# A decoder layer on eight cores: order of the projections, one weight tile more in a freed region, taps moved, parameters on another queue, memory's load and squares reordered

**Trace summary.** One profiled execution on the slowest core, in us unless ns is written; L12 is line 12 of the kernel. 1 busy time (PEld: TensorE's weight loads), 2 busy tenths in 40 slices (PEclk: granted clock), 3 DMA queues, 4 the chain that ended last, 5 costly groups with the idle time before them and its releaser, 6 DMA issues.

```text
span 580.5 us, 7149 instructions; the slowest of 8 cores (575.0 to 580.5 us)
## 1 busy us (share of the span) xinstructions
PE 566.9 (98%) x3074; PEld 410.1 (71%) x3074; DVE 256.7 (44%) x328; ACT 173.8 (30%) x229; POOL 82.7 (14%) x53
## 2 busy tenths in 40 slices
PE   7999999999999999999999999999999899999996
PEld 7887888888888888888888888637777336653332
DVE  3936655454443444444443443874862332121110
ACT  5734421231222321231223321763234132130011
POOL 0000699950000000000000000004640000000000
PEclk9999999999999999999999999999999989999999
DMA  8997322322321321322221321599539999999992
GB/s 222 313 341 247 116 97 72 125 93 73 125 93 72 126 91 73 124 94 72 73 72 73 124 94 72 187 302 342 204 128 305 304 339 342 344 347 348 330 335 87
DMA packets 18048, 106.29 MB, mean 183 GB/s; under 512 B 1889, under 2 KB 3297, under 8 KB 6114
## 3 DMA queue, kind: packets, MB, share of 16 engines
q1 hardware_dynamic: 18016, 105.84, 53.4%
q10 hardware_dynamic: 2, 0.00, 0.0%
HBM read 105.58 MB, written 0.26 MB: 182 GB/s over the span
## 4 chain that ended last, share of the span: by engine, by line
PE 90%; DVE 4%; DMA 4%; ACT 1%; issue 1%; SPq 0%; DVEq 0%; ACTq 0%
PE bank L1287 22%; PE bank L1289 21%; PE bank L1288 21%; PE bank L1681 7%; PE bank L1295 4%; PE bank L1510 4%; PE bank L1695 3%; DMA mem_raw<-in_mem 3%; PE bank L1301 2%; PE bank L1658 1%; DMA w_raw<-in_weights 1%; PE bank L1637 1%; DVE n_lo L893 1%; DVE ss L1108 1%; PE bank L1395 1%
## 5 line engine op out<-in xcount | busy, mean ns | idle before, releaser
L1287 PE MATMUL bank<-n_hi,w_hi 128*128 128x512 f32 x352 | 138.1, 392 | 0.6 <-DVE up L915 0.6
L1288 PE MATMUL bank<-n_lo,w_hi 128*128 128x512 f32 x352 | 137.0, 389 | 0.0
L1289 PE MATMUL bank<-n_hi,w_lo 128*128 128x512 f32 x352 | 137.0, 389 | 0.0
L524 ACT ACTIVATE w_hi<-w_raw 128x2048 fp32r<-128x2048 f32 (+1 forms) x36 | 67.1, 1868 | 124.7 <-PE bank L1289 123.9
L872 DVE TENSOR_TENSOR w_lo<-w_raw,w_hi 128x2048 fp32r<-128x2048 f32 (+1 forms) x36 | 82.4, 2291 | 40.6 <-ACT w_hi L524 40.6
L1287 PEld LDWEIGHTS bank<-n_hi,w_hi 128*128 128x128 f32 x352 | 66.1, 188 | 16.4 <-issue 2.8
L1289 PEld LDWEIGHTS bank<-n_hi,w_lo 128*128 128x128 f32 x352 | 66.1, 188 | 13.9
L1288 PEld LDWEIGHTS bank<-n_lo,w_hi 128*128 128x128 f32 x352 | 66.1, 188 | 13.8 <-issue 0.2
L1287 PE MATMUL bank<-h_hi,w_hi 128*128 128x512 f32 x176 | 68.5, 389 | 0.0
L1288 PE MATMUL bank<-h_lo,w_hi 128*128 128x512 f32 x176 | 68.5, 389 | 0.0
L1289 PE MATMUL bank<-h_hi,w_lo 128*128 128x512 f32 x176 | 68.5, 389 | 0.0
(11 more groups left out here) (227 smaller groups left out, 575.7 us busy)
## 6 DMA issues: line engine op xcount, KB each, us to landing
w_raw<-in_weights SPq DMA_DIRECT2D x93, 1024.0 KB, 16.1
hT<-in_xT SPq DMA_DIRECT2D x8, 256.0 KB, 7.7
w_raw<-in_weights SPq DMA_DIRECT2D x8, 256.0 KB, 8.6
memT_raw<-in_memT SPq DMA_DIRECT2D x1, 1024.0 KB, 22.2
w_raw<-in_weights SPq DMA_DIRECT2D x2, 512.0 KB, 4.0
mem_raw<-in_mem SPq DMA_DIRECT2D x1, 1024.0 KB, 14.5
const<-in_constants SPq DMA_DIRECT2D x1, 352.5 KB, 13.2
u_rows<-in_final_gain SPq DMA_DIRECT2D x1, 256.0 KB, 11.3
```

The source lines that it names most:

```text
L524: act.activation(w_hi[HI_SLOT[n]][:, 0:w], w_raw[RAW_SLOT[n]][:, 0:w], ACT.Copy).then_inc(w_hi_act, 1)
L1287: pe.matmul(dst, w[0], x[0], start=first, stop=False)
L1288: pe.matmul(dst, w[0], x[1], start=False, stop=False)
L1289: return pe.matmul(dst, w[1], x[0], start=False, stop=last)
```

**Timings so far.**

| | before |
|---|---|
| time, median of 3 (lowest to highest) | 583.29 us (582.27 to 584.36) |
| the profiled execution's own time | 582.53 us |
| its span on the slowest core, core 7 | 580.5 us |
| spans of cores 1, 2, 5, 7 | 579.9, 580.0, 579.7, 580.5 us |
| spans of cores 0, 3, 4, 6 | 575.5, 575.2, 575.0, 575.3 us |
| TensorE busy | 566.9 us, 98% |
| VectorE, ScalarE, GpSimd busy | 256.7, 173.8, 82.7 us |
| loaded from memory | 105.58 MB |
| first product with weights begins | 9.66 us |
| parameters' issue on SyncE; first issue of x behind it | 0.72; 1.16 us |
| TensorE's wait for the diagonal before the spread | 0.2 us |
| TensorE's wait for the scaled attention output | 0.4 us |
| memory: issued, time to landing, core 7 | 448.8, 14.5 us |
| memory: issued, time to landing, core 0 | 447.9, 12.1 us |

**Computes.**

```python
h = x + 0.5 * swiglu_ffn(rms_norm(x, ffn1_norm), ffn1_w_gu, ffn1_w_down)      # FF = 2816
n = rms_norm(h, mix_norm)
a, g, q, k, v = split(n @ w_in)                  # conv 512 + 512, q 512, k 512, v 512
u = a * sigmoid(g)
u = silu(layer_norm(causal_depthwise_conv(u, conv_w, conv_b)))               # 31 taps
q, k = apply_rope(q), apply_rope(k)
o = differential_attention(q1, q2, k1, k2, v, lam)                           # 4 heads, 2 x 64
o = rms_norm(o, da_norm_g) * (1 - lambda_init)
h = h + concat([u, o]) @ w_out
h = h + memory_cross_attention(rms_norm(h, xattn_norm), rms_norm(mem, mem_norm),   # 256 tokens
                               w_xq, w_xkv, w_xo)
h = h + 0.5 * swiglu_ffn(rms_norm(h, ffn2_norm), ffn2_w_gu, ffn2_w_down)
y = rms_norm(h, final_norm)
```

**Modification.**

- Projections of one chunk go gate, query, value instead of query, gate, value. The low and high parts of the second key tile are made behind projection tile 4 instead of 1. The spread of the token norm and the scaling of the rotary tables come after the last projection tile.
- The products of windows and taps move: one buffer into the rows of the sums (`ss`, `sq`), one behind `aT`, one stays at the region's start. The upper 8 KB of the region of `up` and of the product `hf` then hold a weight tile from the time at which the queries are set until `xk` 3. `squares` and `o_r` move out of that region.
- The parameters are loaded on ScalarE's queue instead of SyncE's.
- The memory's load is issued ahead of one weight tile instead of behind it, and ScalarE squares the second half of the residual before it waits for the memory.
- The attention output is inverted and scaled in two halves.

```diff
-PROJECTED = [(k, kind) for k in range(DC) for kind in ("q", "conv_g", "conv_a")]
+PROJECTED = [(k, kind) for k in range(DC) for kind in ("conv_g", "q", "conv_a")]
...
+RAW_BUFFERS += [(AT["k", 0] + 0.5, AT["xk", 3])]
...
-    for tile, at in ((("k", 0), ("p", 0)), (("k", 1), ("p", 1)), (("v", 0), ("k", 0)), (("v", 1), ("v", 0))):
+    for tile, at in ((("k", 0), ("p", 0)), (("k", 1), ("p", 4)), (("v", 0), ("k", 0)), (("v", 1), ("v", 0))):
...
-        squares = at("squares", E + 6 * KB, [P, DC, OWN])
-        o_r, xp = at("o_r", E + 8 * KB, [P, HEADS, OWN]), at("xp", E + 8 * KB, [P, 2, M])
+        o_r, xp = at("o_r", E, [P, HEADS, OWN]), at("xp", E + 8 * KB, [P, 2, M])
...
+        squares_at = top[0]
         ss, sq = more("ss", [P, T]), more("sq", [P, T])
...
-        taps_at = [E + 8 * KB, E, E + 4 * KB]
+        taps_at = [squares_at, top[0] + 4 * KB + 4 * KB, E]
...
+        squares = at("squares", top[0], [P, DC, OWN])
         u_win = more("u_win", [P, CC, CW])
...
-        raw_at += [0, ..., H + 16 * KB, TR]
+        raw_at += [0, ..., H + 16 * KB, E + 4 * KB, TR]
...
-                elif s in (SLOTS + 10, SLOTS + 15):
+                elif s == SLOTS + 15:
+
+                    sp.wait_ge(q_set, 2)
+                elif s in (SLOTS + 10, SLOTS + 16):
...
-            sp.dma_start(par[:, :], columns).then_inc(par_landed, 16)
...
             for n in range(2, N_TILES):
+                if RAW_SLOT[n] == SLOTS + 2 and RAW_BEFORE[n] is None:
+
+                    sp.wait_ge(w_used, AT["v", 1] + 1)
+                    sp.dma_start(mem_raw[:, :, :], mem.rearrange("(t p) d -> p t d", p=P)).then_inc(mem_landed, 16)
                 load(n)
...
-                if RAW_SLOT[n] == SLOTS + 2 and RAW_BEFORE[n] is None:
-
-                    sp.wait_ge(w_used, AT["v", 1] + 1)
-                    sp.dma_start(mem_raw[:, :, :], mem.rearrange("(t p) d -> p t d", p=P)).then_inc(mem_landed, 16)
...
                 elif kind == "xq":
                     if i == 0:
+                        own_square(0, 1)
                         act.wait_ge(w_used, IN_RESIDUAL + 1)
                         act.wait_ge(mem_landed, 16)
                         memory_squares(0)
-                        own_square(0, 1)
...
+            act.dma_start(par[:, :], columns).then_inc(par_landed, 16)
             act.wait_ge(consts_set, 2)
...
-                if m == 1:
+                if m == 2:
                     pool.wait_ge(q_set, 2)
...
-                    elif i == 4:
-                        dve.wait_ge(r_spread, 2)
-                        dve.wait_ge(trig_done, 2)
-                        dve.tensor_tensor(ang_c[:, :], ang_c[:, :], bank[:, 7, :], ALU.mult).then_inc(table_done, 1)
-                        dve.scalar_tensor_tensor(out=ang_s[:, :], ...).then_inc(table_done, 1)
                     elif i == 5:
                         dve.wait_ge(q_copied, 2)
...
                             dve.tensor_copy(rows_out[:, :, a, :], rows_in[:, :, 1 - a, :]).then_inc(q_permuted, 1)
+                        dve.wait_ge(r_spread, 2)
+                        dve.wait_ge(trig_done, 2)
+                        dve.tensor_tensor(ang_c[:, :], ang_c[:, :], bank[:, 7, :], ALU.mult).then_inc(table_done, 1)
+                        dve.scalar_tensor_tensor(out=ang_s[:, :], ...).then_inc(table_done, 1)
...
-                    invert(o_r[:, :, :])
-                    dve.scalar_tensor_tensor(out=op_a[:, CC:2 * CC, :], in0=attended(), scalar=da_gain,
-                                             in1=o_r[:, :, :], op0=ALU.mult, op1=ALU.mult).then_inc(o_scaled, 1)
+                    for b in range(2):
+                        pair = slice(2 * b, 2 * b + 2)
+                        invert(o_r[:, pair, :])
+                        dve.scalar_tensor_tensor(out=op_a[:, CC + 2 * b:CC + 2 * b + 2, :], in0=attended()[:, pair, :],
+                                                 scalar=da_gain, in1=o_r[:, pair, :], op0=ALU.mult,
+                                                 op1=ALU.mult).then_inc(o_scaled, 1)
...
-                    elif i == 4:
+                    elif i == len(PROJECTED) // 4 - 1:
                         spread(1, 7)
...
-                             {0: head_sums, 3: lambda: fold_rows("out", 0)}.get(i))
+                             {0: head_sums, 2: lambda: pe.wait_ge(o_scaled, 2), 3: lambda: fold_rows("out", 0)}.get(i))
```

More of the change, by code:

```diff
@@ L297, in hybrid_layer @@
         raw_at = [ring + 8 * KB * (1 + s) for s in range(SLOTS)] + [HI + 16 * KB, HI, HI + 8 * KB]
-        raw_at += [0, 16 * KB, 24 * KB, H, H + 8 * KB, norms_at, aT_at, TR + 8 * KB, ring, TR, 8 * KB, H + 16 * KB, TR]
+        raw_at += [0, 16 * KB, 24 * KB, H, H + 8 * KB, norms_at, aT_at, TR + 8 * KB, ring, TR, 8 * KB, H + 16 * KB, E + 4 * KB, TR]
         hi_at = [HI, HI + 8 * KB, HI + 16 * KB]
@@ L1114, in after @@
                         dve.tensor_tensor(keep_r[0:CONV_ROWS, :], r_conv, keep[0:CONV_ROWS, :], ALU.mult).then_inc(table_done, 1)
-                    elif i == 4:
-                        dve.wait_ge(r_spread, 2)
-                        dve.wait_ge(trig_done, 2)
-                        dve.tensor_tensor(ang_c[:, :], ang_c[:, :], bank[:, 7, :], ALU.mult).then_inc(table_done, 1)
-                        dve.scalar_tensor_tensor(out=ang_s[:, :], in0=ang_s[:, :], scalar=rope_sign, in1=bank[:, 7, :],
-                                                 op0=ALU.mult, op1=ALU.mult).then_inc(table_done, 1)
                     elif i == 5:
@@ L1126, in after @@
                             dve.tensor_copy(rows_out[:, :, a, :], rows_in[:, :, 1 - a, :]).then_inc(q_permuted, 1)
+                        dve.wait_ge(r_spread, 2)
+                        dve.wait_ge(trig_done, 2)
+                        dve.tensor_tensor(ang_c[:, :], ang_c[:, :], bank[:, 7, :], ALU.mult).then_inc(table_done, 1)
+                        dve.scalar_tensor_tensor(out=ang_s[:, :], in0=ang_s[:, :], scalar=rope_sign, in1=bank[:, 7, :],
+                                                 op0=ALU.mult, op1=ALU.mult).then_inc(table_done, 1)
                         dve.wait_ge(table_done, 3)
@@ L1333, in columns @@
                                      start=k == 0, stop=k == DC - 1)
+                if kind == "conv_g":
+                    pe.wait_ge(own_n_done, k + 1)
                 if kind == "q":
-                    pe.wait_ge(own_n_done, k + 1)
                     columns(0, 3, 2)
```

**Forecast.** TensorE, busy 98% of the span, was taken as the bound. Terms of 5.0 us for the gap plus 0.4, 0.2 and 0.4 made 6.0, counted as 5.5: 577.8 us, range 575.6 to 580.8.

**After the run.** Run time went down by 1.3%.

| | before | after |
|---|---|---|
| time, median of all runs | 583.04 us | 575.39 us |
| ratio, with its 95% interval | | 0.987 (0.9854 to 0.9885) |
| slowest span of the profiled execution | 580.5 us | 572.9 us |
| spans of the eight cores | 575.0 to 580.5 us | 570.9 to 572.9 us |

The account below looks back on a forecast made before the run.

Parts of the forecast that it names:

- The size of the gap: Where the residual's squares are summed: TensorE stands 3.3 us, then 1.7 us at a low clock, 5.0 us in all.
- What closes it: At the residual's squares: squaring before the wait readies the parts at about 461.2; issuing memory one tile earlier gives about 3 us.
- The additional tile: Late weight loads: gives nothing by itself, keeps room between 568.3 and 574, moves the loads' end forward by 3 us.
- the spread no longer waits for its diagonal: Spread of the token norm, at the projections: its wait for the diagonal goes, 0.2 us.
- The attention's scaling in halves: Scaling of the attention output: done in two halves, it gives 0.4 us.
- the parameters' move: Front of the load queue: the parameters' issue leaves it, 0.4 us.
- a start that might not give its part: Kernel start: a load path shared there may not give its part, so 5.5 of 6.0 us are counted.
- The way to the other side: Last loads unmoved, TensorE waits for last tiles at lower clock, late parameters delay first gain: 584.5 us; slower given 0.02.

**Why the direction was right and the size too small.**

**The main cause of the gain is a pair: a TensorE gap closed, and one more weight tile fetched early so that the loads' end does not give it back.** On the slowest core the stretch with the cross-attention's query products, in which TensorE had stood for the sums of the residual's squares, fell from 13.75 to 8.56 us, 5.19 of the 7.6 us gained there. With squares first and the memory issued a tile earlier, but no additional tile, that stretch was 8.56 us on every core too, and the program still took 580.75 us against 582.48, ratio 0.9974 (0.9953 to 0.9995): on one of the cores that begin last, TensorE waited for each of the last four weight tiles, and its last stage with weights, `down2`, took 23.06 us instead of 19.64. With the additional tile added to these two, six cores read had no such wait (19.64 us in `down2`); with the whole change but the tile, six cores had 20.3 to 24.0 us there. The tile alone left both cores read where they were, 575.0 and 579.7 us. Most of the rest of the gain is the projections: 1.77 us less there and 0.30 us more in keys and values, 1.47 us.

**The size of the gap: right on the slowest core.** The forecast gave 5.0 us for it, 3.3 us of standing and 1.7 us at a low clock; 5.19 us were measured on that core and 1.0 to 1.4 on the four that ended near 575 us, where about 1 was forecast. Of the other three cores near 580 us, two gained 4.7 us in this stretch and one 3.1, where about 5 were forecast for each. The clock part is right too: from 465 to 480 us the granted clock was 0.89 before (0.50, the lower of its levels, from 467 to 469) and is 1.00 after, and the twelve products that took 4.44 us take 2.78.

**What closes it: right, but only half seen.** The forecast had the order of the squarings as the remedy and the earlier issue of the memory's load as a help behind it. With the order changed alone, the stretch took 8.6 to 9.7 us, so this does remove most of the gap, and what is left, a wait of up to 1.0 us for copied rows, is the lateness behind the memory's squares that the earlier issue was to remove. Not forecast was that the earlier issue needs no help: alone it made the stretch 8.6 us on all eight cores. For one tile less in front the forecast took about 3 us; the memory landed 3.4 us sooner after its issue on the slowest core (11.1 against 14.5 us).

**The additional tile: right in what it does, wrong in the room.** The forecast said that it gives nothing by itself, keeps room, and moves the loads' end by 3 us. Measured with the tile alone were 2.5 to 3.8 us on a core near 580 us, and 3.9 us (568.3 to 564.4) on the slowest core with the whole change; without it came the loss it was to prevent. This is the term that a look at the waits of the kernel before cannot give: the wait that takes the gain isn't there yet. It was seen by setting the end of the loads, 568.3, against the use of the last tile, 574. But the last tile was in only at 570.1 on that core, so 3.8 us of room were there and not 5.7, and on the cores near 575 us 0.1 to 1.2 us. By the forecast's own figures 3 us of room would have been left after the change; 0.6 us were left on the slowest core and 0.05 on two others, whose last stage took 0.17 us longer.

**The projections: the step that failed.** The forecast put 0.2 us on them, as "the spread no longer waits for its diagonal". The stage fell by 1.77 us and keys and values gave back 0.30, so the term was 1.47 us; alone it made the program 0.9968 (0.9951 to 0.9985) of its time. The list of waits shows only 0.2 us there, because the loss is no wait: it is steps in which one of four strips of the array is busy, and the change between strips and full width at each break. Both stand in the timeline of the kernel before: four steps of 0.43 us with one weight load each ahead of a break, and three breaks, where the change leaves two steps of three loads there and two breaks. This term, too small by 1.3 us, is most of the 2.15 us by which the gain was larger than forecast.

**Small terms.** The attention's scaling in halves brought 0.60 us against 0.4. For the parameters' move 0.4 us were forecast, and 0.35 were measured on the slowest core. It was not run by itself, but over all profiled executions the latest core's first product comes at 9.5 to 10.0 us in the eight with the parameters on SyncE, and at 9.2 to 9.3 us in the three with them on ScalarE. The Trainium skill, in DMA: Bandwidth & Descriptors, Issuing engines are not separate DMA queues, says that issuing from several engines saves only the issuer's time; the trace agrees, since x is first issued at 0.72 us instead of 1.16 and nothing more is gained.

**The sum.** The terms forecast made 6.0 us and were cut to 5.5, for a start that might not give its part. It gave 0.35 of its 0.4 us. With the projections at their measured size the same sum is 6.0 - 0.2 + 1.5 = 7.3 us, and 7.65 were measured; the range ended at 575.6, the time is 575.39. The way to the other side that was named, waiting for the last tiles, is what happens without the tile, and came with it only as these 0.17 us on two cores.

**What stays open.** How much the order of the squarings, the earlier issue and the tile give over the whole span of a core near 580 us without the projections was not measured; one such core had the 8.56 us of the query stretch and no wait at the end. How much of the projections' gain is the order and how much the moved spread was read from the timeline, not run apart. Why some cores begin 2 to 2.5 us later than others in every profiled execution was not looked into.

**What to carry to other kernels.**

Before a gap in the middle is priced, set the landing of the last tile, not only the time at which the queue stops being full, against its first use, and do it on every core: here the room was 3.8 us on the slowest core and 0.1 us on another. If the room is less than the gap, the gain comes back there as a wait that no trace of the present kernel shows, and it takes a buffer that comes free while the queue has slack, here for one of 97 tiles, to keep it. When narrow products run side by side in strips of the array, what stands last before a break runs alone: count the steps of each strip between two breaks, end each piece with the widest, and put breaks together. For a load that an engine waits for, look first at where it is issued, then at the order of the engine's work.

**What the runs showed of the hardware that was not expected.**

Two changes, the order of the squarings and the earlier issue of the memory's load, that each removed a TensorE wait of up to 3.3 us and its slow clock moved the program by 0.2% apiece, with the DMA engines full from about 460 us to the last tiles, at 320 to 350 GB/s. A wait for weights there costs more than it reads: with both of these and without the tile, one core shows 2.5 us of waits in four pieces, but `down2` is 3.4 us longer, because each tile between two waits takes 1.94 us instead of the 1.74 us (15.67 us for nine tiles) of the unbroken flow. The granted clock stayed at 1.00 through these short waits of 0.5 to 0.8 us; after the one of 3.3 us it fell, to 0.50 from 467 to 469 us, and so it did after one of 2.3 us with the tile alone, to 0.50 from 466 to 468 us.
